# Cross keys and values in alternation, weight slots at other times, and a recurrent state cut by the decay

## What was changed

**Order.** xk and xv alternate in pairs through the part of `oa`. The order is written out in `ORDER`:

```diff
-ORDER += _k[:4] + chunks("oa0")[:2] + _k[4:5] + chunks("oa1")[:2] + _k[5:6] + chunks("oa0")[2:] + _k[6:7] + chunks("oa1")[2:]
-ORDER += _k[7:] + chunks("oa2") + _v[:1] + chunks("oa3") + _v[1:3] + chunks("xq") + _v[3:]
+_oa = [chunks(f"oa{_j}") for _j in range(4)]
+ORDER += _k[:4] + _oa[0][:2] + _v[:2] + _oa[1][:2] + _oa[0][2:] + _k[4:6] + _oa[1][2:] + _v[2:4] + _oa[2] + _k[6:] + _oa[3]
+ORDER += chunks("xq") + _v[4:]
```

```diff
+EARLY = {AT["k0", 0]: OWN_C + 3, AT["k0", 1]: OWN_C + 3,
+         AT["xk", 4]: AT["xv", 1], AT["xk", 5]: AT["xv", 1] + 1, AT["xk", 6]: AT["xv", 3], AT["xk", 7]: AT["xv", 3] + 1}
-MEM_C = [max(AT[("v1", j)], FIRST["v1"] + 6 + 2 * j) for j in range(KC)]
-MSS_C = LAST["xk"] - 4
-KMT_C = LAST["xk"] + 9
+MEM_C = [FIRST["xk"] - 8 + 2 * j for j in range(4)] + [AT["xv", j] + 2 for j in range(KC // 2)]
+MSS_C = LAST["xk"] + 1
+KMT_C = LAST["xk"] + 11
-X2_C = [LAST[f"oa{j}"] + 2 for j in range(4)]
+X2_C = [LAST["oa0"] + 2, LAST["oa1"] + 4, LAST["oa2"] + 3, LAST["oa3"] + 3]
-MEM_FROM = (FIRST["v1"] + 6, FIRST["v1"] + 14)
+MEM_FROM, MEM_UNTIL = (FIRST["xk"], AT["xk", 4]), (AT["xv", 3], LAST["xv"])
...
-                    if c == MEM_C[j] + LEAD:
-                        act.wait_ge(w_used, AT[("v1", j)] + 1)
+                    if c == MEM_C[j]:
+                        act.wait_ge(w_used, AT["v1", 1] + 1 if j < 4 else AT["xv", j - 4] + 1)
                         act.wait_ge(mem_in[j // 4], 16)
-                        split_input(j, mem_pair(j), mem_hi, "mem_norm")
+                        for k in range(KT):
+                            act.activation(mem_h[:, j % 4, k, :], mem_pair(j)[:, k, :], ACT.Copy, scale=col("mem_norm", KT * j + k))\
+                               .then_inc(mem_hi, 1)
...
-                    if c == MEM_C[j] + LEAD:
-                        split_input(j, mem_pair(j), mem_hi, mem_lo, "mem_norm")
+                    if c == MEM_C[j]:
+                        dve.wait_ge(mem_sq, j + 1)
+                        for k in range(KT):
+                            t = KT * j + k
+                            dve.wait_ge(mem_hi, t + 1)
+                            dve.scalar_tensor_tensor(out=mem_l[j // 4][:, t % (KD // 2), :], in0=mem_pair(j)[:, k, :],
+                                                     scalar=col("mem_norm", t), in1=mem_h[:, j % 4, k, :].bitcast(F32),
+                                                     op0=ALU.mult, op1=ALU.subtract).then_inc(mem_lo, 1)
```

```diff
-         "R16": GATE_C[1] + HALF, "R11": OT_C[1] + 1, "R12": OT_C[1] + 1, "R13": XQ_C + 2,
-         **{n: LAST["xv"] for n in ("W0", "W1", "X0", "X1", "X2", "X3")}}
+         "R16": GATE_C[1] + HALF, "R11": AT_C[3] + 1, "R12": RSS_C, "R13": XQ_C + 2,
+         **{f"X{n}": AT["v1", 2 * n + 1] for n in (1, 2, 3)}, **{n: LAST["xv"] for n in ("W0", "W1", "X0")}}
...
+                    if slot == "R12":
+                        sp.wait_ge(y_summed, 2)
...
+                    if slot in ("X1", "X2", "X3"):
+                        sp.wait_ge(w_used, AT["v1", 2 * int(slot[1]) + 1] + 1)
+                    if slot in ("W0", "W1", "X0"):
                         sp.wait_ge(w_used, LAST["xv"] + 1)
```

**Decay.** GpSimd's two products with `valid` are gone. VectorE multiplies the decay at the first token of each later block of 64 by the `valid` of the token before it, so that a scan over zero-padded tokens starts anew:

```diff
-            mask(0)
-            powers("q0")
-            mask(1)
-            powers("k0")
+            powers("q0", "k0")
...
+                        edge = ga[:, :, T:S].rearrange("p f (n t) -> p f n t", t=T)[:, :, :, 0]
+                        kept = valid[:, T - 1:S - 1].rearrange("p (n t) -> p n t", t=T)[:, :, 0].unsqueeze(1)
+                        dve.tensor_tensor(edge, edge, kept.broadcast_to([P, HALF, S // T - 1]), ALU.mult).then_inc(cut, 1)
```

```diff
-                pool.wait_ge(s_sq, 4 * i + 4)
-                fold(sq, KD, x_sum, s_summed)
+                for j in range(1, 4):
+                    pool.wait_ge(s_sq, 4 * i + j + 1)
+                    if j > 1:
+                        pool.wait_ge(pool_s, mine.n)
+                    pool.tensor_tensor(sq[:, 0:4, :], sq[:, 0:4, :], sq[:, 4 * j:4 * j + 4, :], ALU.add).then_inc(pool_s, mine.one())
+                pool.wait_ge(pool_s, mine.n)
+                pool.tensor_tensor(sq[:, 0:2, :], sq[:, 0:2, :], sq[:, 2:4, :], ALU.add).then_inc(s_summed, 1)
```

More of the change, by code:

```diff
@@ L332, in build @@
         memT = [at(PLACES[s], f"memT{i}", [P, KD // 2, S]) for i, s in enumerate(MEM_SLOT)]
+        mem_l = [at(PLACES[s], f"mem_l{i}", [P, KD // 2, S], F32R) for i, s in enumerate(MEM_SLOT)]
+        mem_h = at(PLACES["X0"], "mem_h", [P, 4, KT, S], F32R)
         def work(kb, name, shape):
@@ L473, in open_slot @@
                         sp.wait_ge(aux_done[b], r + 1)
-                    if slot in ("R11", "R12"):
-                        b, r = AUX[("ot", 1)]
+                    if slot == "R11":
+                        b, r = AUX[("at", 3)]
                         sp.wait_ge(aux_done[b], r + 1)
+                        sp.wait_ge(tok_normed, 2)
+                    if slot == "R12":
+                        sp.wait_ge(y_summed, 2)
                     if slot == "R13":
@@ L700, in wide @@
                     for b in range(TB):
-                        x_h, x_l = (xT[:, t, o + b * P:o + (b + 1) * P] for o in (0, LO))
+                        part = slice(b * P, (b + 1) * P)
+                        if g in ("xk", "xv"):
+                            x_h, x_l = mem_h[:, i % 4, k, part], mem_l[i // 4][:, KT * (i % 4) + k, part]
+                        else:
+                            x_h, x_l = xT[:, t, part], xT[:, t, LO + b * P:LO + (b + 1) * P]
                         to = acc[BANKS[g][b][0]][:, :]
@@ L835, in step @@
                 if kind in ("ss2", "ss3"):
-                    pe.wait_ge(s_summed, 2 if kind == "ss2" else 4)
-                    mm = pe.matmul(to[:, 0:1], x_sum[:, :, :].rearrange("p a t -> p (a t)"), over[:, 0:1], start=True, stop=True)
+                    pe.wait_ge(s_summed, 1 if kind == "ss2" else 2)
+                    for h in range(2):
+                        for n in range(2):
+                            mm = pe.matmul(to[h * T:(h + 1) * T, 0:1], sq[:, n, :], over[:, 0:1], start=n == 0, stop=n == 1)
                 if kind == "xqss":
@@ L1131, in steps @@
                         to_accs(f"yr{i}", dc(C_R2)[0:T])
-                    if c == LAST[f"v{i}"] + LEAD:
+                    if c == (LAST["v1"] + LEAD if i else KT_C[1] + LEAD + 1):
                         if i == 0:
-                            act.wait_ge(h_ready, 2)
+                            for u in range(2):
+                                read(("kt", 1, u))
                         else:
@@ L1139, in steps @@
                 if c == LAST["xk"] + LEAD:
+                    read(("pv", 1))
                     to_tok("xk", "mem")
```

65 lines of the change are left out of this document (33 added, 32 removed).

## What the kernel has to compute

```python
h = rmsnorm(x, attn_norm);  q, k, v, xr, yr = split(h @ w_in)
o_attn = subln(softmax(q1 k1 + bias) @ v - lam * softmax(q2 k2 + bias) @ v)      # 8 heads, block-causal
a = exp(-8 * sigmoid(ga) * softplus(-rg_lambda));  u = (xc * gx) * sqrt(1 - a * a)
h_rnn[t] = a[t] * h_rnn[t - 1] + u[t];  o_rnn = rmsnorm(h_rnn * gelu(yr))
x = x + concat(o_attn, o_rnn) @ w_out
m = rmsnorm(mem, mem_norm)                                # 256 memory tokens
k = rmsnorm(m @ wk);  v = m @ wv;  q = rmsnorm(rmsnorm(x) @ wq)   # 4 heads of 128
x = x + (softmax(q k / sqrt(128)) @ v) @ wo
g, u = split(rmsnorm(x) @ w_gate_up);  x = x + (silu(g) * u) @ w_down            # width 5632
```

## Where the time went without the edit

| | |
|---|---|
| median of 3 runs | 623.03 us (621.63 to 624.56) |
| profiled execution, its own time | 621.92 us |
| its span, slowest core | 620.0 us (616.8 to 620.0 on the 8 cores) |
| TensorE matmul busy | 529.7 us, 85% |
| VectorE, ScalarE, GpSimd busy | 181.6, 186.4, 57.8 us (29%, 30%, 9%) |
| HBM read | 197.38 MB, mean 320 GB/s over the span |
| weight loads of 1 MiB, us to landing | 5.5 (xk_w) to 34.9 (w_gate_up), medians by tensor |

### One profiled run, no edit

How to read it: one execution, slowest core, us unless ns; L and a number is a source line. 1 busy time by engine, 2 the same in 40 slices (tenths; PEclk the granted TensorE clock), 3 DMA queues, 4 the chain that set the end, 5 groups by cost and what they waited for, 6 DMA issues and landing times.

```text
span 620.0 us, 6239 instructions; the slowest of 8 cores (616.8 to 620.0 us)
## 1 busy us (share of the span) xinstructions
PE 529.7 (85%) x2462; PEld 277.5 (45%) x2462; DVE 181.6 (29%) x284; ACT 186.4 (30%) x311; POOL 57.8 (9%) x71
## 2 busy tenths in 40 slices
PE   4999899999999999999999998677577666786755
PEld 3876566666675665555634443122122121232211
DVE  3594627558644882344130000000000000000000
ACT  4571757674636672333121111000000010000000
POOL 1114003011401330022020000000000000000000
PEclk9999999999999999999999999999999999989999
DMA  8999999999877799999999999999999999999995
GB/s 231 336 329 343 331 332 310 336 338 335 282 227 263 244 336 346 328 335 343 342 337 332 317 336 341 354 327 336 320 342 350 337 318 344 327 343 349 341 317 186
DMA packets 29525, 198.71 MB, mean 320 GB/s; under 512 B 3336, under 2 KB 4232, under 8 KB 6328
## 3 DMA queue, kind: packets, MB, share of 16 engines
q1 hardware_dynamic: 28080, 195.31, 93.6%
q0 software_dynamic: 752, 2.27, 1.4%
q10 hardware_dynamic: 664, 0.73, 0.4%
HBM read 197.38 MB, written 0.92 MB: 320 GB/s over the span
## 4 chain that ended last, share of the span: by engine, by line
PE 44%; DMA 37%; ACT 2%; issue 1%; DVE 1%; POOL 1%; SPq 0%; ACTq 0%; DVEq 0%
DMA raw_R<-in_w_gate_up 26%; PE acc L715 19%; PE acc L703 7%; PE acc L704 6%; PE acc L705 6%; DMA raw_R<-in_w_down 5%; DMA raw_X<-in_w_down 5%; PE acc L728 1%; PE aux L734 1%; PE aux L815 1%; POOL sq L568 1%; ACT w_hi L1211 0%; PE aux L745 0%; DVE w_lo_R L1580 0%; PE aux L807 0%
## 5 line engine op out<-in xcount | busy, mean ns | idle before, releaser
L715 PE MATMUL acc<-raw_R,x2T 128*64 128x512 f32 x544 | 126.4, 600 | 33.3 <-DMA raw_R<-in_w_gate_up 33.3
L703 PE MATMUL acc<-w_hi,xT 128*128 128x512 f32 x252 | 102.8, 408 | 1.9 <-DVE w_lo_R L1580 1.8
L1580 DVE TENSOR_TENSOR w_lo_R<-raw_R,w_hi 128x1024 fp32r<-128x1024 f32 x63 | 77.8, 1249 | 73.7 <-ACT w_hi L1211 73.7
L704 PE MATMUL acc<-w_lo_R,xT 128*128 128x512 f32 x252 | 98.8, 392 | 0.0
L705 PE MATMUL acc<-w_hi,xT 128*128 128x512 f32 x252 | 98.5, 391 | 0.0
L715 PEld LDWEIGHTS acc<-raw_R,x2T 128*64 128x64 f32 x544 | 35.9, 136 | 113.1 <-issue 69.7
L1554 DVE TENSOR_TENSOR hT<-gate,acc 128x256 f32<-128x256 f32 x11 | 4.6, 421 | 229.4 <-ACT gate L1185 229.4
L1211 ACT ACTIVATE w_hi<-raw_R 128x1024 fp32r<-128x1024 f32 x63 | 64.6, 1050 | 13.3 <-DMA raw_R<-in_w_in 6.9
L1180 ACT ACTIVATE accs<-acc,rs 128x512 f32<-128x512 f32 x22 | 15.1, 687 | 148.8 <-PE acc L715 143.4
L703 PEld LDWEIGHTS acc<-w_hi,xT 128*128 128x128 f32 x252 | 47.4, 188 | 25.6 <-issue 13.0
L705 PEld LDWEIGHTS acc<-w_hi,xT 128*128 128x128 f32 x252 | 47.3, 188 | 10.5
(11 more groups left out here) (209 smaller groups left out, 416.1 us busy)
## 6 DMA issues: line engine op xcount, KB each, us to landing
raw_R<-in_w_gate_up SPq DMA_DIRECT2D x64, 1024.0 KB, 32.9
raw_R<-in_w_in SPq DMA_DIRECT2D x37, 1024.0 KB, 24.6
raw_R<-in_w_out SPq DMA_DIRECT2D x16, 1024.0 KB, 9.7
raw_X<-in_w_gate_up SPq DMA_DIRECT2D x16, 1024.0 KB, 34.9
raw_R<-in_w_down SPq DMA_DIRECT2D x16, 1024.0 KB, 33.5
raw_W<-in_w_gate_up SPq DMA_DIRECT2D x8, 1024.0 KB, 33.8
raw_R<-in_xk_w SPq DMA_DIRECT2D x4, 1024.0 KB, 5.5
raw_R<-in_xv_w SPq DMA_DIRECT2D x4, 1024.0 KB, 12.5
```

The source lines that it names most:

```text
L703: pe.matmul(to, x_h, hi[:, k, :], start=first, stop=False)
L704: pe.matmul(to, x_h, lo[:, k, :], start=False, stop=False)
L715: mm = pe.matmul(bank(g)[k * T:(k + 1) * T, :], stationary(g, tiles[n]), raw_of(c)[:, k, :], start=i == 0, stop=n >= len(tiles) - KT)
L1580: dve.tensor_tensor(lo_of(c), raw_of(c), w_hi[:, n % RING].bitcast(F32), ALU.subtract).then_inc(lo_ready, KT)
```

## A guess before measuring

The end was taken to follow weight loads issued by TensorE's release at v1's third pair. Slots 6.2 plus early k0 splits 1.0 gave 7.2 us off 621.92, 614.7; plus 1.1 to the median, 615.8 us, range 611.5 to 621.0.

## On the chip

New time over old: 0.9924, so faster.

The changed kernel took **617.91 us** (median of 5 runs, 617.38 to 619.31) where the kernel before took 623.03 (621.63 to 624.56). The ratio is 0.9924, with a 95% interval from 0.9905 to 0.9944, a gain of 5.1 us. The forecast was 615.8 us, a gain of 7.2; its range ran from 611.5 to 621.0. The profiled execution took 617.67 us, its span 616.0.

A forecast was written before the change was run, and what follows sets the result against it.

The forecast's parts named there:

- What bounds the kernel: Loads issued by TensorE's release of v1's third pair (209.2 us) fix the end; each one more saves 3.1 us.
- two places behind the hole: After the DMA dip at 164 to 218 us: loads of g0's second pair and W0; slots judged released in time, no loss.
- The slots: R12, X1 and X2 open earlier, so 20 loads instead of 18 by v1's third pair's release: 6.2 us gained.
- two loads more at the same release: At v1's third pair's release, two extra loads already issued, each worth 3.1 us at the end: 6.2 us.
- The issue itself of xv_w into X2: Sign to look for in the changed profile: this load should go out at about 208 us.
- Early splits of k0: At 66.86 us TensorE's 1.05 us wait for k0's low part goes; bounds nothing and 1.05, taken as 1.0 us gained.
- lower bound's reason: For k0's early splits: the next waits, for the recurrent chain, take the gain up, leaving nothing.
- Decay: Two mask products leave GpSimd, two small products join VectorE; no matmul waits at that place, so nothing gained.
- Cross part: Around xk's norm and xq, waits delay TensorE 1 us, inside 2 to 4 us free before W0's release: cost nothing.
- 1, the shared memory gives less: From 216 us to the last landing, 334 instead of 337 GB/s costs 3.5 us: 619.3 us; chance 0.08.
- 2, the norm of xk stops TensorE: TensorE 8 to 10 us late at the last value chunk leaves 3 us or less gained: 620 to 623 us; chance 0.09.
- 3, the ring of four: Memory pair splits taking 10 us delay xk's chunks 4 to 7, 13.6 us in all: 626.1 us or more; chance 0.07.
- 4, more than two loads: The whole DMA dip fills, 4.8 MB or 14.3 us: 607.7 us; chance 0.06.

The follow-up runs named there:

- e7_r12_late: Changed kernel with slot R12 opening only after the heads' output, as before the change; 612.91 us, 2.5 us slower than e5_same_again.
- e2_old_slots: Changed kernel with slots R11, R12, X1, X2 and X3 opening where they opened before; 630.7 us, ratio 1.007 to the kernel before.
- e6_x3_late: Changed kernel with slot X3 opening only after the last value chunk, as before the change; 614.16 us, 3.7 us slower than e5_same_again.
- e3_early_k0: Kernel before plus only the early splits of k0's first two chunks; 626.79 us, ratio 1.0009 to the kernel before.
- e11_no_early_k0: Changed kernel with the splits of k0's first two chunks at their old place; 611.7 us, ratio 0.9884 to the kernel before.
- e5_same_again: Changed kernel, unchanged, on another chip; 610.46 us, ratio 0.9882 to the kernel before (617.76 us there).
- e10_cut_alone: Kernel before plus only the cut of the decay: two mask products leave GpSimd, two small products join VectorE; ratio 0.9986, 0.9 us less.
- e0_before: Kernel before, unchanged, run again to see its cores' granted clocks; 626.59 us, ratio 1.0003.
- e8_delay8: Changed kernel with xq's first chunk multiplied nine times instead of once on TensorE; 615.82 us, 5.4 us slower than e5_same_again.
- e1_same: Changed kernel, unchanged, on the same chip as e0_before; 620.15 us, ratio 0.9898 to the kernel before.

## Afterwards

### Why the forecast was near, and where it missed

**What bounds the kernel** held for the changed kernel, and not as a rule. There the end follows TensorE's release at v1's third pair and the number of loads issued by then, 20 against 18 before; with 19 (e7_r12_late) B is 3.2 us longer. But the rule looks only at that one release. e2_old_slots has 18 loads there, like the kernel before, and its B is 7 us longer, as its queue is all but dry for the last time 28.6 us further on. e6_x3_late has all 20 and loses 3.5 us at places between 240 and 300 us. I had checked two places behind the hole as they stand in the changed kernel and found them to hold; they do, and one slot less than that isn't enough.

**The slots, 6.2 us: mis-sized, 5.4 measured** (B 37.8 to 32.4 us). The step "two loads more at the same release" took it that the load of the release lands as late after it as before. On cores 0 to 5 (means of a trace) the queue was all but dry before: the load ahead landed 0.3 to 0.5 us behind the release, and the released load took 5.8 to 6.0 us. Now the load ahead lands 2.4 to 3.2 us behind it, and the released one takes 6.8 to 7.1. From that landing to the 28th are ten loads before, 31.9 us, and eight now, 25.4: 6.5 us gained, less 1.0 for the later landing. So about a third of one load fills what was waiting time of the other. Core 7 of before, whose 7.0 us I took the earlier trace rows, hid this. The issue itself of xv_w into X2, forecast for about 208 us from core 7's 209.2, came at 206.9 us on core 0, where the release before had been at 208.7, and at 213.5 on the late core 7.

**Early splits of k0, 1.0 us: 0.75 measured** (e3_early_k0, e11_no_early_k0). The wait of 1.05 goes entirely; in the mean 0.3 us of the gain are taken up by a wait that follows, which was the lower bound's reason. It is TensorE's wait for the load of a gate weight, and it differs by core: on cores 0 to 2 of e5_same_again A is 155.1 us, while on core 4 the wait grows from 0.5 us in the kernel before to 1.55, and A is 156.6, no less than without the early splits (156.2 in e11_no_early_k0). Core 4 of e5_same_again:

```profile
72.40 0.67 PE L806 MATMUL aux<-xc,gaw 128*128 128x256 f32 x2 [1.55 <-DMA gxw<-in_gate_x_w]
```

**Decay, nothing: wrong, 1.0 us gained** (e10_cut_alone, A 157.2 to 156.3). "No matmul waits at that place" was false. A wait of 0.8 us for the low part of k0's chunk 6 stood in the trace, 32 us behind the one I looked at, on the same line. The step weighed the work that GpSimd loses and VectorE takes on, and didn't look at what else was slow while the mask products ran. The view of groups hid it: a mean of 1.249 us over 63 instructions is made of one of 2.74 and others that nearly all took 1.22.

**Sum.** 5.4 + 0.75 + 1.0 = 7.1 us, beside 7.2 forecast: two terms too large and one put at nothing that happen to cancel; that the sum is so near is luck. The two later comparisons, each on one chip, say 6.4 [5.0 to 7.8] and 7.3 [5.9 to 8.6].

**The 5.1 of the first comparison.** Its two profiles were taken at different clocks: 0.986 to 0.997 before, 0.956 to 0.974 after. On core 7 the changed kernel reaches the end of v1's third pair 4.3 us later (209.2 to 213.5), makes up 4.9 us in B and 3.3 in C, and so lands its last load 3.9 us earlier (614.1 to 610.2). The 4.3 is not the change's: e0_before, the kernel before, is at that point at 214.5 us on its core 7. Whose the 3.3 is stays open: C of e0_before is 363.7 on cores 0 to 5 and 367.0 on its core 7. The forecast had no term for the clock or for the chip. That these make the 2 us between 5.1 and 7.2 is likely and not shown, since of the times of before in that comparison only one has its clocks on record.

**Cross part, nothing: held.** TensorE took 92.4 us from v1's third pair to the last value chunk before and 93.6 now at full clock (e5_same_again), 1.2 more, for which I had put 1; some 1.7 us are still free there (e8_delay8), inside the 2 to 4 us less 1.2. Of the eight low parts of the memory from 236 to 270 us on core 0 three took 1.6 us and one 0.95 instead of the 0.480 that I used, each of them beside one of GpSimd's sums of the squares; the other four took 0.47 to 0.49. No wait of TensorE ends with one of them. The new way of summing the squares for ss2 and ss3 was run only as a part of the whole change.

**Rivals.** 1, the shared memory gives less: it falls. The 3.5 us that it costs don't show in C, which is 363.7 before and 364.3 after on one chip, and 362.8 in e10_cut_alone and 361.5 in e11_no_early_k0 on another; and the rate from 300 to 380 us is 343 GB/s on core 0, above the 334 of core 7 before. The Trainium skill (HBM Reference, Specifications) has some 358 GB/s as the share of each of two streaming cores; 343 is below it, and the share wasn't reached. 2, the norm of xk stops TensorE: waits of 2.0 us stood around xq, in the free part. 3, the ring of four: no wait of TensorE at xk's chunks 4 to 7. 4, more than two loads: the stretch from 182 to 200 us stays at 250 GB/s, since the slots come back one by one there.

### What to carry to other kernels

Where a queue of loads runs dry, count the loads that can be issued by the last release that finds it dry; each slot more is one load, less the part that fills that release's own latency. Which release that is depends on the slots, so the same count must be made at the next narrow places, on more than one core. Before costing an instruction on GpSimd at nothing, look for VectorE instructions of the same shape that take longer than their fellows while it runs: min/median/max of a group shows them, the mean doesn't. Read what an edit does in stretches between landmarks of the trace, on cores whose granted clock is the same; the time alone couldn't tell edits worth 0.75 us.

### What the hardware showed that I had not expected

VectorE's subtraction with both inputs in SBUF took 2.744 us (3.072 in another trace) instead of 1.224 while GpSimd's product of 2.40 us ran. On each of the eight cores it ended 1.10 us behind that product, whether it took 1.86 or 3.48 us.

Cores 6 and 7 had a granted clock of 0.90 to 0.91 over the first 60 us in the first profile of the changed kernel and in e0_before, e2_old_slots and e3_early_k0, and 0.85 in e1_same, while cores 0 to 5 had 0.98 to 1.00; e5_same_again and e10_cut_alone had 1.00 on all eight. So the cores of one die were not granted one clock: cores 4 and 5 belong to the same die, and from 36 to 54 us of the changed kernel's first profile they stood at 1.00, where cores 6 and 7 stood at 0.81. From 300 to 400 us those same five traces stand at 0.86 to 0.94 on all cores, with TensorE of the changed kernel's core 0 busy for 78 of 80 us, where e5_same_again and e10_cut_alone were granted 0.97 to 1.00. C was 361.2 to 364.3 us in the former and 361.5 and 362.8 in the latter, and 366.5 in the first profile of before, whose clock there was 0.98 and over. So no cost of that low clock stands out from the spread of C, where the DMA engines are busy all the time (a share of 1.00) and the loads set the end.
